# Causal masks moved from TensorE to GpSimd and VectorE, narrow diagonal tiles paired, projections paced anew

## The edit

Scores on the diagonal get no mask matmuls. After the exponential, GpSimd (`affine_select`) zeroes the triangle of kind 0, and VectorE ANDs the kind 1 block with a word that is 0 or -1 by core. The two tiles of kind 0 and 1 that are 256 or 128 queries wide share one PSUM buffer and one PT buffer, which makes 6 diagonal steps of a head where there were 8; their exponentials stay apart. The share of the projections that should be done at a step goes by `spare`, ScalarE's time less TensorE's in each step, and no longer by ScalarE's time alone. Unchanged hunks of loading and of the host's tables are left out.

```diff
@@ -226,8 +225,7 @@
...
     ident = pers.take([128, 128], BF16)
-    tri = pers.take([128, 128], BF16)
-    omask = pers.take([128, 128], BF16)
+    ocap = pers.take([128, 2, 64], F32).bitcast(mybir.dt.int32)
...
@@ -525,13 +522,15 @@
     for i in range(4):
         for h in range(4):
             tiles = []
-            for c in range(4):
-                tiles += [(0, 4 * i + c, 128 * c, True), (1, 4 * i + c, 128 * c, True)]
+            for c in range(2):
+                tiles += [[(0, 4 * i + c, 128 * c, 0, True)], [(1, 4 * i + c, 128 * c, 0, True)]]
+            for c in range(2, 4):
+                tiles.append([(0, 4 * i + c, 128 * c, 0, True), (1, 4 * i + c, 128 * c, 512 - 128 * c, True)])
             for cc in range(4 * i):
-                tiles += [(0, cc, 0, False), (1, cc, 0, False)]
-            for n, (kind, cc, cs, diag) in enumerate(tiles):
-                steps.append(dict(i=i, h=h, kind=kind, cc=cc, cs=cs, diag=diag, first=(n == 0),
-                                  last=(n == len(tiles) - 1), hid=hid, kt=16 * kind + cc))
+                tiles += [[(0, cc, 0, 0, False)], [(1, cc, 0, 0, False)]]
+            for n, subs in enumerate(tiles):
+                steps.append(dict(i=i, h=h, subs=subs, first=(n == 0), last=(n == len(tiles) - 1), hid=hid,
+                                  width=sum(512 - u[2] for u in subs)))
             hid += 1
     NS = len(steps)
 
@@ -539,54 +538,71 @@
 
     def emit_qk(n):
         st = steps[n]
-        i, h, cs, kt = st["i"], st["h"], st["cs"], st["kt"]
+        i, h = st["i"], st["h"]
         buf = n % 2
         s_of[n] = buf
-        for m in range(2):
-            mm(Sps[:, buf, m, cs:512], KT[64 * m:64 * m + 64, h, kt * 128:(kt + 1) * 128],
-               QT[64 * m:64 * m + 64, h, i * 512 + cs:(i + 1) * 512], True, not st["diag"],
-               reads=["KT%d_%d" % (h, kt // 4), "qo%d_%d" % (i, h)], writes=["pb%d" % (2 * buf + m)], tp=(64 * m, 0))
-        if st["diag"]:
-            mask, mkey = (tri, "tri") if st["kind"] == 0 else (omask, "omask")
+        for kind, cc, cs, off, diag in st["subs"]:
+            kt = 16 * kind + cc
             for m in range(2):
-                mm(Sps[:, buf, m, cs:cs + 128], ident, mask, False, True, reads=["ident", mkey],
-                   writes=["pb%d" % (2 * buf + m)])
-
+                mm(Sps[:, buf, m, off:off + 512 - cs], KT[64 * m:64 * m + 64, h, kt * 128:(kt + 1) * 128],
+                   QT[64 * m:64 * m + 64, h, i * 512 + cs:(i + 1) * 512], True, True,
+                   reads=["KT%d_%d" % (h, kt // 4), "qo%d_%d" % (i, h)], writes=["pb%d" % (2 * buf + m)], tp=(64 * m, 0))
+
+    def exp_pieces(st):
+        out = []
+        for kind, cc, cs, off, diag in st["subs"]:
+            b0 = (kind * 16 + cc - 4 * st["i"] + 12) * 5
+            if st["h"] == 0:
+                cuts = [(max(cs, 256 * u), 256 * u + 256, b0 + u) for u in range(2) if max(cs, 256 * u) < 256 * u + 256]
+            else:
+                cuts = [(cs, 512, b0 + 1 + st["h"])]
+            out += [(off + a - cs, off + b - cs, bi) for a, b, bi in cuts]
+        return out
+
+    caps = []
     pt_of = {}
     pt_user = {}
     pv_done = set()
 
     def emit_exp(n):
         st = steps[n]
-        cs, h = st["cs"], st["h"]
         buf = s_of[n]
         PT, ptkey = PT_ring.next()
         prev = pt_user.get(ptkey)
         assert prev is None or prev in pv_done, ("PT ring too small", n, prev)
         pt_user[ptkey] = n
         pt_of[n] = (PT, ptkey)
-        b0 = (st["kind"] * 16 + st["cc"] - 4 * st["i"] + 12) * 5
-        if h == 0:
-            pieces = [(cs, 256, b0), (max(cs, 256), 512, b0 + 1)]
-        else:
-            pieces = [(cs, 512, b0 + 1 + h)]
-        for (a, b, bi) in pieces:
-            if a < b:
-                S.op("act", lambda e, a=a, b=b, bi=bi: e.activation(PT[:, :, a:b], Sps[:, buf, :, a:b], AF.Exp,
-                                                                    bias=btab[:, bi:bi + 1], scale=0.125),
-                     reads=["pb%d" % (2 * buf), "pb%d" % (2 * buf + 1), "btab"], writes=[ptkey])
+        for a, b, bi in exp_pieces(st):
+            S.op("act", lambda e, a=a, b=b, bi=bi: e.activation(PT[:, :, a:b], Sps[:, buf, :, a:b], AF.Exp,
+                                                                bias=btab[:, bi:bi + 1], scale=0.125),
+                 reads=["pb%d" % (2 * buf), "pb%d" % (2 * buf + 1), "btab"], writes=[ptkey])
+        for kind, cc, cs, off, diag in st["subs"]:
+            if diag and kind == 0:
+                blk = PT[:, :, off:off + 128]
+                S.op("pool", lambda e, blk=blk: e.affine_select(blk, blk, [[0, 2], [1, 128]], ALU.is_ge, 0.0,
+                                                               base=0, channel_multiplier=-1),
+                     reads=[ptkey], writes=[ptkey])
+            elif diag:
+                blk = PT[:, :, off:off + 128]
+                blk = blk.bitcast(mybir.dt.int32)
+                caps.append((n, lambda blk=blk, ptkey=ptkey: dve(
+                    lambda e: e.tensor_tensor(blk, blk, ocap, ALU.bitwise_and),
+                    [ptkey, "ocap"], [ptkey], 0.25, exp_end[n] + LAT)))
 
     def emit_pv(n):
         st = steps[n]
-        cs, h, kt = st["cs"], st["h"], st["kt"]
+        h = st["h"]
         PT, ptkey = pt_of[n]
         pv_done.add(n)
-        for m in range(2):
-            for qc in range(cs // 128, 4):
-                g = 4 * m + qc
-                mm(Ops[:, g // 3, g % 3, :], PT[:, m, qc * 128:(qc + 1) * 128], Vh[:, kt, h, 0:129],
-                   st["first"] and g % 3 == 0, st["last"],
-                   reads=["V%d" % kt, "Vones", ptkey], writes=["pb%d" % (4 + g // 3)], shared=True)
+        for u, (kind, cc, cs, off, diag) in enumerate(st["subs"]):
+            kt = 16 * kind + cc
+            for m in range(2):
+                for qc in range(cs // 128, 4):
+                    g = 4 * m + qc
+                    a = off + qc * 128 - cs
+                    mm(Ops[:, g // 3, g % 3, :], PT[:, m, a:a + 128], Vh[:, kt, h, 0:129],
+                       st["first"] and u == 0 and g % 3 == 0, st["last"] and u == len(st["subs"]) - 1,
+                       reads=["V%d" % kt, "Vones", ptkey], writes=["pb%d" % (4 + g // 3)], shared=True)
 
     clk = dict(pe=0.0, act=0.0, dve=0.0, pool=0.0)
     LAT = 0.2
@@ -735,15 +751,15 @@
         side["done"] += 1
 
     def exp_cost(st):
-        w = 512 - st["cs"]
-        if st["h"] == 0 and w > 256:
-            return 0.57 + 2 * w * 0.00076
-        return 0.28 + 2 * w * 0.00076
+        return sum(0.28 + 2 * (b - a) * 0.00076 for a, b, bi in exp_pieces(st))
+
+    def spare(st):
+        return max(0.0, exp_cost(st) - 0.2 - st["width"] * (0.00042 + 0.056 / 64)) + (0.3 if st["first"] else 0.0)
 
     cum = [0.0]
     for st in steps:
-        cum.append(cum[-1] + exp_cost(st))
-    SPAN = cum[-1] - 24.0
+        cum.append(cum[-1] + spare(st))
+    SPAN = cum[-24]
     R2 = region(R2_OFF, 32768)
     wg_aps = [R2.take([128, 8, 256], BF16) for _ in range(2)]
     Wb = R2.take([128, 4, 1024], BF16)
@@ -772,6 +788,7 @@
     qk_n, pv_n = 0, 0
     stage = [0]
     exp_end = {}
+    pt_ready = {}
     mode = [0]
     chains, late = [], []
     flips = []
@@ -780,6 +797,11 @@
         if mode[0] != m:
             mode[0] = m
             clk["pe"] += 0.1
+
+    def run_caps(upto, limit):
+        while caps and (caps[0][0] <= upto or exp_end[caps[0][0]] + LAT <= limit):
+            n, fn = caps.pop(0)
+            pt_ready[n] = max(pt_ready[n], fn())
 
     def run_late(limit):
         while chains:
@@ -808,6 +830,7 @@
         if stage[0] == 1 and side["end"]:
             stage[0] = 2
             after_conv()
+        run_caps(-1, clk["pe"])
         run_late(clk["pe"])
         t = clk["pe"]
         while qk_n < NS and steps[qk_n]["i"] not in q_ready:
@@ -820,7 +843,7 @@
         if qk_n < NS and qk_n - pv_n < len(PT_ring.aps):
             r_qk = max(exp_end[qk_n - 2] + LAT if qk_n >= 2 else 0.0, q_ready[steps[qk_n]["i"]])
         if pv_n < qk_n:
-            r_pv = exp_end[pv_n] + LAT
+            r_pv = pt_ready[pv_n] + LAT
             if steps[pv_n]["first"]:
                 r_pv = max(r_pv, o_free[0], o_free[2] - 0.3)
         frac = min(1.0, cum[qk_n] / SPAN)
@@ -853,19 +876,18 @@
             st = steps[qk_n]
             set_mode(1)
             emit_qk(qk_n)
-            clk["pe"] += (512 - st["cs"]) * 0.00042
-            if st["diag"]:
-                set_mode(0)
-                clk["pe"] += 0.11
+            clk["pe"] += st["width"] * 0.00042
             emit_exp(qk_n)
             clk["act"] = max(clk["act"], clk["pe"] + LAT) + exp_cost(st)
             exp_end[qk_n] = clk["act"]
+            pt_ready[qk_n] = clk["act"] + sum(0.75 for u in st["subs"] if u[4])
             qk_n += 1
         elif pick == "pv":
             st = steps[pv_n]
             set_mode(0)
+            run_caps(pv_n, 0.0)
             emit_pv(pv_n)
```

(12 more changed lines are left out.)

## What the kernel has to compute

```python
xn = rmsnorm(x, norm_mix_g)
u = xn @ w_in                       # 5120 columns: b, c, v_a, q, k, v, gates
y_a = short_gated_conv(b, c, v_a, conv_w) @ w_a_out
# attention, 4 heads, two softmax maps each (d = 64), value dim 128
bias = -slopes * dist
s = jnp.where(dist >= 0, s + bias, -jnp.inf)
p = jax.nn.softmax(s, axis=-1)
a = p[:, :, 0] - lam * p[:, :, 1]
o = rmsnorm(einsum('bhqk,bkhv->bqhv', a, v), subln_g) * (1.0 - lam_init)
x = x + (g_a * y_a + g_b * (o @ w_b_out)) @ w_o
x = x + square(relu(rmsnorm(x, norm_mlp_g) @ w_mlp_in)) @ w_mlp_out
return rmsnorm(x, norm_final_g)
```

## The kernel as it stood

| quantity | value |
|---|---|
| time, median of 3 runs | 1248.42 us (lowest 1246.85, highest 1382.58) |
| profiled execution | 1246.68 us, span 1245.1 us on core 3 |
| granted TensorE clock, mean of core 3 | 0.991 |
| TensorE busy | 1190.1 us, 96% |
| ScalarE, VectorE, GpSimd busy | 643.8, 596.2, 62.1 us |
| stretch 170 to 230 us, busy of 60: TensorE, ScalarE, VectorE, GpSimd | 58.61, 47.14, 30.01, 4.06 |
| stretch 290 to 350 us | 59.36, 50.13, 21.96, 3.15 |
| stretch 410 to 470 us | 59.91, 54.41, 21.72, 2.01 |
| exponentials of attention (L575), first and last start | 171.5 and 551.0 us |
| mask matmuls, 128x128 (L294) | x256, 36.5 us busy |

### Profiler output for the unedited kernel

The page is one execution under the profiler, slowest core; times in us unless marked ns, Lnnn a source line. Parts: engine busy times, 40 slices in busy tenths (PEclk is TensorE's granted clock), DMA queues, the critical chain, the costliest instruction groups (busy, mean ns, idle before and its releaser), DMA issues.

```text
span 1245.1 us, 27807 instructions; the slowest of 8 cores (1238.4 to 1245.1 us)
## 1 busy us (share of the span) xinstructions
PE 1190.1 (96%) x7688; PEld 591.8 (48%) x7688; DVE 596.2 (48%) x964; ACT 643.8 (52%) x1010; POOL 62.1 (5%) x78
## 2 busy tenths in 40 slices
PE   3799999999999999999999999999999999999994
PEld 1355455555555555554444444444444444444442
DVE  3566426353434434323346436427364554637765
ACT  3455347888877897777755774330302112030066
POOL 0000001000000000000000000000000000000024
PEclk9899999999999999999999999999999999999998
DMA  8567310000100000018740507010321303031024
GB/s 169 154 179 185 75 35 2 2 3 2 36 2 3 2 2 3 2 36 150 186 104 1 135 2 131 23 34 1 68 32 38 68 1 68 1 69 21 14 86 186
DMA packets 17192, 71.97 MB, mean 58 GB/s; under 512 B 2416, under 2 KB 2672, under 8 KB 14608
## 3 DMA queue, kind: packets, MB, share of 16 engines
q0 software_dynamic: 6768, 35.65, 16.8%
q1 hardware_dynamic: 10272, 34.55, 8.0%
HBM read 97.46 MB, written 8.39 MB: 85 GB/s over the span
## 4 chain that ended last, share of the span: by engine, by line
PE 91%; DMA 2%; DVE 2%; ACT 2%; issue 1%; POOL 0%; DVEq 0%; ACTq 0%; POOLq 0%; SPq 0%
PE ps_all L294 71%; PE ps_all L291 11%; PE ps_all L296 7%; PE ps_all L315 1%; DMA big<-xs 1%; DMA big<-w_in 1%; ACT big L302 1%; DVE big L609 0%; ACT big L575 0%; DVE big L1089 0%; DVE big L318 0%; PE ps_all L641 0%; DVE big L1071 0%; ACT big L1084 0%; ACT big L304 0%
## 5 line engine op out<-in xcount | busy, mean ns | idle before, releaser
L294 PE MATMUL ps_all<-big 128*128 128x512 bf16 (+2 forms) x4416 | 950.0, 369 | 18.1 <-DVE big L318 14.9
L294 PEld LDWEIGHTS ps_all<-big 128*128 128x128 bf16 x4416 | 406.2, 98 | 500.7 <-issue 54.6
L575 ACT ACTIVATE big<-ps_all,big 128x512 bf16<-128x512 f32 (+3 forms) x384 | 313.8, 866 | 68.3 <-PE ps_all L296 26.9
L1059 ACT ACTIVATE big<-ps_all 128x512 bf16<-128x512 f32 x128 | 76.4, 597 | 336.6 <-PE ps_all L294 336.2
L1071 DVE TENSOR_TENSOR big<-ps_all,big 128x512 f32<-128x512 f32 x256 | 176.3, 691 | 39.2 <-PE ps_all L294 35.4
L291 PE MATMUL ps_all<-big 128*128 128x129 bf16 x2176 | 165.5, 221 | 3.2 <-DVE big L609 1.1
L291 PEld LDWEIGHTS ps_all<-big 128*128 128x128 bf16 x2176 | 129.3, 98 | 43.1 <-issue 35.7
L1060 DVE TENSOR_TENSOR big<-big 128x512 bf16<-128x512 bf16 x128 | 54.6, 426 | 165.9 <-ACT big L1059 165.9
L296 PE MATMUL ps_all<-big 64*128 64x512 bf16 (+3 forms) x640 | 114.6, 354 | 2.3 <-ACT big L575 1.1
L302 ACT ACTIVATE big<-big 128x1024 bf16<-128x1024 f32 (+1 forms) x65 | 68.6, 1055 | 60.0 <-PE ps_all L294 25.5
L318 DVE TENSOR_TENSOR big<-ps_all,big 128x1024 bf16<-128x1024 bf16 (+1 forms) x49 | 59.0, 1205 | 40.3 <-PE ps_all L315 40.3
(11 more groups left out here) (57 smaller groups left out, 387.7 us busy)
## 6 DMA issues: line engine op xcount, KB each, us to landing
big<-xs SPq DMA_DIRECT2D x48, 512.0 KB, 6.3
big<-w POOLq DMA_DIRECT2D x16, 1024.0 KB, 12.4
big<-w_g POOLq DMA_DIRECT2D x16, 512.0 KB, 7.6
out<-big SPq DMA_DIRECT2D x16, 512.0 KB, 3.0
big<-w_in POOLq DMA_DIRECT2D x12, 512.0 KB, 7.3
big<-w_o POOLq DMA_DIRECT2D x1, 2048.0 KB, 23.0
big<-w_a POOLq DMA_DIRECT2D x1, 1024.0 KB, 8.4
big<-w_b POOLq DMA_DIRECT2D x1, 1024.0 KB, 8.2
```

Of the source, the lines that this page charges most:

```text
L294: S.op("pe", lambda e: e.matmul(out, lhsT, rhs, start=start, stop=stop), reads=reads, writes=writes)
L575: S.op("act", lambda e, a=a, b=b, bi=bi: e.activation(PT[:, :, a:b], Sps[:, buf, :, a:b], AF.Exp, bias=btab[:, bi:bi + 1], scale=0.125), r ...
L1059: S.op("act", lambda e: e.activation(r, ph, AF.Relu), reads=[phk], writes=[rk])
```

## Forecast, written ahead of the run

The prediction took TensorE to bound attention. Its terms, 20 + 6 - 3 - 3 + 1 = 21 us saved, gave a forecast of 1227 us, range 1216 to 1243.

## Timing with the edit

New time over old: 0.9888, so faster.

The kernel after took 1232.89 us (median of four runs) against 1247.63 us, a ratio of 0.9888 with an interval of 0.9871 to 0.9905: 14.7 us less, inside the predicted range, and less than the 21 us of the sum. The profiled executions differ by as much (1246.68 and 1233.42 us). One execution in four of both kernels was disturbed on a die (1382.58 and 1351.69 us) and is left out of the ratio; without it the medians are 1246.85 and 1232.37 us.

The account below looks back on a forecast made before the run.

Parts of the forecast that it names:

- Masks off TensorE: In attention: removing 128 pairs of mask matmuls from TensorE, at a mean of 0.16 us each, saves 20 us.
- Pairing: In attention's diagonal steps: 32 score steps fewer, each saving its fixed part of 0.18 us, gives 6 us.
- The masks' new place: Between exponential and value product: 64 selections on GpSimd and 64 ANDs on VectorE, mostly hidden by eight buffers, cost 3 us.
- ScalarE becoming the limit: In attention's wide tiles and at the end: ScalarE becomes locally limiting as the stretch shrinks, costing 3 us.
- The new pacing: In attention: the new rule for the share of projections may return 1 us.
- The rival that would have cancelled the gain: In attention: selections of 1.5 us or more stall TensorE about 0.4 us at each of 64, 26 us, giving 1249 us.

## Afterwards

### Why the kernel became 15 us faster, and not the 21 us that the sum had

The forecast was 1227 us in a range of 1216 to 1243. The main cause of the gain is the one forecast, matmuls taken off a TensorE that bounds attention. The kernel before with its 256 mask matmuls simply left out took 1233.44 us instead of 1246.31: attention shortened by 11.4 of its 379.9 us. With pairing, the new pacing and the new place of the masks added, the whole change shortened it by 11.2 us, and the time went from 1247.63 to 1232.89 us.

The terms of the sum, one by one, in us of attention:

- **Masks off TensorE, 20 us forecast, 11.4 measured.** The forecast took a pair of mask matmuls at 0.12 us, and at 0.3 us for one pair in five, where scores follow. Both prices and the share were right where nothing waits (0.12 us in the median of 105 pairs; 0.31 to 0.32 us at ten of the 23 pairs before scores). What failed is that every pair was counted at its full price: at the places of the masks the starts moved together by 16.2 us, for about half of the scores that follow another step at once were then late, and everywhere else TensorE's waits took 4.9 us back. Its idle time grew from 5.3 to 9.4 us when only the masks were taken out.
- **Pairing, 6 us forecast, 1.7 measured** by undoing it (3.6 us in the time, 1236.46 against 1232.89). The fixed part of a score step that I read from starts is real; it isn't all on the path, or the paired order loses some of it again; that was not tried apart.
- **The masks' new place, 3 us charged, 5.6 measured** by leaving out selections and ANDs (1228.43 us): 4.1 for the selections, 1.5 for the ANDs. I had spread it over all 64 selections. In fact it is nil in blocks 2 to 4 of 512 queries (325.6 us with, 326.1 us without) and 5.8 us in the first, which took 45.0 us with and 39.2 us without.
- **ScalarE becoming the limit, 3 us charged.** Wrong as put. ScalarE was idle for 55.3 us before exponentials after the change (68.3 before), and from 220 to 530 us, where the wide tiles are, TensorE's idle time was 3.0 us before and 3.5 us after. Where exponentials do come late is in the first block, behind its narrow tiles: one wait of TensorE for them took 1.56 us, at 188.21 us.
- **The new pacing, 1 us forecast, 5.1 measured** by putting the old rule back (373.8 against 368.7 us of attention, 1238.91 against 1232.89 us). The step failed by size and helped the total: this repaid a third of the miss of the first two terms, which is luck and not foresight. With the old rule the gain would have been 8.5 us (1238.91 against 1247.44 us), inside the wide range all the same. TensorE's idle time from 220 to 530 us is 3.5 us with the new rule and 5.7 us with the old; from 165 to 220 us it is 7.8 and 9.3 us, at a granted clock of 0.94 and 0.88, with two more half groups of projections done in the first block.

Measured one by one these are 11.4 + 1.7 + 5.1 - 5.6 = 12.6 us, against 11.2 us for the whole; the terms were measured in different orders of work and needn't add up closer. That the time came out only 6 us short of the sum is in part luck: too much for the masks and for pairing was offset by too little for the pacing, and 3.5 of the 14.7 us are none of attention's.

The step that was missing altogether is the first block. There a head has no tiles but those of the diagonal, so it lasts 8 us and not the 18 us and more of later heads before the change, and VectorE's fixed work for each head (reciprocal, eviction of three banks in 1.49 us, four operations of the norm of about 0.69 us, the copy back) has to fit between two of them. In the new order this chain from one head to the next binds: value products waited up to 2.20 us for the eviction of the head before, and 5.8 us in all, against 1.1 us before, none of it in the first block. The block got 9.8 us longer (35.2 to 45.0); 3.5 to 4.4 us of that is projections moved into it. The stalls are there without any selection or AND (waits of 1.54 us for an exponential and of 0.57 and 1.69 us for the eviction), with the old pacing, and with the tiles unpaired, so none of these alone makes them; selections and ANDs lengthen them. Nor does the relief of TensorE: with only the masks taken out of the old order the block took 33.1 us. What it is about the new order that makes the chain bind was not isolated. One candidate is in all the variants of the new order and was not tried: its model of clocks plans the value products 0.75 us later for each masked tile, also where the masks are left out.

My first theory after the result, that the small power operation queued on GpSimd behind a selection holds everything up, fell. With the selections gone VectorE still waited 13.3 of its 14.6 us for that operation, the kernel before had waited 18.5 us for it, and with the triangles cut on VectorE the kernel was slower, 1238.56 us, though its order had moved too.

The clock fell there too. The granted clock was 0.84 and 0.83 in the 20 us from 190 us on, where it had been 1.00, after TensorE had been busy for only 7.57 of 10 us. That is some 3.3 us more at most. The clock fell behind idle time of TensorE, so I count it as its consequence, which no run tried apart: with selections and ANDs left out it was 0.88 and 0.95 in two stretches of 10 us, with the old pacing 0.66 in the worst. It did not follow every wait: behind the longest one, of 2.20 us at 214.25 us, it stayed at 1.00.

The rival that would have cancelled the gain, selections of 1.5 us or more, was built on the 1012 ns of GpSimd's power operation, which the forecast called its smallest; the trace before also has memory fills of 98 to 350 ns on GpSimd. The selection took 448 ns on the mean and 406 ns at least. The Trainium skill lists in the "GPSIMD Engine Reference", under "1. Specifications", that GpSimd's SBUF interfaces are shared with VectorE, with contention when VectorE has two SBUF inputs; the trace agrees, for the selection at 183.43 us lasted 0.82 us beside such an operation of VectorE (L636, a product of two SBUF operands, 183.30 to 183.98 us).

What stays open is about 3 us: the time fell by 14.7 us and attention by 11.2. The work after attention took the same time to 0.1 us. The slowest core came to attention 2.2 us sooner, in a part that the change hardly touches, and that was not tried apart. Part of it is which core comes last: the mean of the eight cores fell by 12.4 us, from 1241.7 us (13 executions) to 1229.3 us (three), and the slowest stood 2.0 to 4.4 us above that mean before and 1.1 to 2.1 us after.

### What to carry to other kernels

What an operation costs an engine is read from the distance between its neighbours with it and without it, here 0.12 us for a pair and 0.31 us between two score steps. Price times count is the most that it can give back, also on an engine that is busy all the time: some 20 us by these prices, of which 16.2 us came free at the places of the masks, and 4.9 us went back into waits elsewhere. The dearer price belongs in the sum only where the next operation is ready. When the order of a stage is planned anew, look at its shortest repetition first: there the fixed work of the other engines, here a head's eviction and norm, becomes the limit, while long repetitions hide it. And where an order is fixed at build time by a model of clocks, a change of the pacing rule is no small term: it was worth 5.1 us here where the work removed was worth 11.4.

### What the runs showed of the hardware

- Size alone does not price an operation of GpSimd: a selection over 128x256 bf16 took 448 ns on the mean (406 to 888) and a power over 128x4 f32 took 1012 ns.
- A bitwise AND of 128x128 int32 words on VectorE took 287 ns, and masks a block of 128x256 bf16.
- A pair of 128x128 matmuls between scores of 64 rows and 128-row work cost 0.12 us of TensorE, and 0.31 us between two score steps (start to start, where nothing waits).
- Idle stretches of some 2 us were twice followed by 1.2 GHz for about 3.3 us (a granted clock of 0.84 and 0.83 over 10 us) and once by none, on a core whose other stretches of attention show 0.99 or 1.00.
